# A root-mean-square division moved behind the matrix product, and the rounding of recurrent states moved one round on

**Trace summary.** How to read it: one execution, slowest core, us unless ns; L and a number is a source line. 1 busy time by engine, 2 the same in 40 slices (tenths; PEclk the granted TensorE clock), 3 DMA queues, 4 the chain that set the end, 5 groups by cost and what they waited for, 6 DMA issues and landing times.

```text
span 1583.8 us, 21843 instructions
## 1 busy us (share of the span) xinstructions
PE 1507.2 (95%) x7371; PEld 1197.7 (76%) x7371; DVE 832.4 (53%) x1259; ACT 579.4 (37%) x934; POOL 656.7 (41%) x314
## 2 busy tenths in 40 slices
PE   8999889999999999999889999999999999999997
PEld 6777657778888888878667777666787888888886
DVE  5362185684554636865668423665546556554121
ACT  3423363342322323432774324554233223223222
POOL 4333355344444444434224344443443444444442
PEclk9999989999999999999999999999999999999999
DMA  5523320345555555523223225210232333333332
GB/s 143 154 81 101 93 68 27 120 130 162 163 163 169 157 169 156 153 67 103 63 70 92 68 83 101 36 41 27 72 101 67 93 97 102 93 93 100 92 91 89
DMA packets 285174, 160.24 MB, mean 101 GB/s; under 512 B 44930, under 2 KB 272770, under 8 KB 285114
## 3 DMA queue, kind: packets, MB, share of 16 engines
q1 hardware_dynamic: 285114, 159.46, 35.2%
HBM read 156.78 MB, written 5.80 MB: 103 GB/s over the span
## 4 chain that ended last, share of the span: by engine, by line
PE 46%; issue 36%; POOL 12%; ACT 3%; DVE 2%; DMA 1%; POOLq 0%; ACTq 0%; SPq 0%; DVEq 0%
PE ps L1863 13%; PE ps L1865 12%; PE ps L1864 12%; POOL WL L644 11%; PE ps L2312 2%; PE ps L2120 1%; PE ps L2323 1%; PE ps L2336 1%; PE ps L2149 1%; PE ps L2135 1%; PE ps L2182 1%; ACT WH L755 1%; ACT LP L923 0%; ACT LP L1145 0%; DVE LP L1450 0%
## 5 line engine op out<-in xcount | busy, mean ns | idle before, releaser
L644 POOL TENSOR_TENSOR WL<-Wraw,WH 128x1024 fp32r<-128x1024 f32 (+2 forms) x239 | 572.0, 2394 | 849.9 <-ACT WH L755 849.9
L1863 PE MATMUL ps<-actH,WH 128*128 128x512 f32 x1256 | 501.2, 399 | 28.1 <-ACT gR L1069 6.6
L755 ACT ACTIVATE WH<-Wraw 128x1024 fp32r<-128x1024 f32 (+2 forms) x239 | 246.1, 1031 | 709.1 <-PE ps L1865 686.0
L1865 PE MATMUL ps<-actH,WL 128*128 128x512 f32 x1256 | 491.5, 391 | 0.0
L1864 PE MATMUL ps<-actL,WH 128*128 128x512 f32 x1256 | 491.4, 391 | 0.0
L1863 PEld LDWEIGHTS ps<-actH,WH 128*128 128x128 f32 x1256 | 237.0, 189 | 96.5 <-issue 16.5
L1865 PEld LDWEIGHTS ps<-actH,WL 128*128 128x128 f32 x1256 | 237.2, 189 | 50.4
L1864 PEld LDWEIGHTS ps<-actL,WH 128*128 128x128 f32 x1256 | 237.5, 189 | 49.2 <-issue 1.9
L1863 PE MATMUL ps<-UH,WH 128*128 128x512 f32 x576 | 228.6, 397 | 10.2 <-DVE T L1717 4.1
L1865 PE MATMUL ps<-UH,WL 128*128 128x512 f32 x576 | 225.6, 392 | 0.0
L1864 PE MATMUL ps<-UL,WH 128*128 128x512 f32 x576 | 225.5, 392 | 0.0
(11 more groups left out here) (267 smaller groups left out, 1472.0 us busy)
## 6 DMA issues: line engine op xcount, KB each, us to landing
Wraw<-in_w_ff SPq DMA_DIRECT2D x64, 512.0 KB, 4.1
Wraw<-in_w_in SPq DMA_DIRECT2D x56, 512.0 KB, 4.0
wada<-in_w_ada SPq DMA_DIRECT2D x64, 384.0 KB, 4.1
Wraw<-in_w_up SPq DMA_DIRECT2D x44, 512.0 KB, 3.8
Wraw<-in_w_down SPq DMA_DIRECT2D x16, 448.0 KB, 3.6
Wraw<-in_w_proj_rnn SPq DMA_DIRECT2D x16, 320.0 KB, 3.1
Wraw<-in_w_proj_mla SPq DMA_DIRECT2D x8, 512.0 KB, 3.8
Wraw<-in_w_out SPq DMA_DIRECT2D x8, 512.0 KB, 3.8
```

What stands on the lines that cost most here:

```text
L644: nc.gpsimd.tensor_tensor(WL[slot][:, 0:kts, :], Wraw[slot][:, 0:kts, :], WH[slot][:, 0:kts, :].bitcast(F32), ALU.subtract).then_inc(s_lo, 1)
L755: A(WH[slot][:, 0:kts, :], Wraw[slot][:, 0:kts, :], ACT.Copy).then_inc(s_hi, 1)
L1863: MM(o, wh, ah, start=first, stop=False)
L1865: return MM(o, wl, ah, start=False, stop=last)
```

**Timings so far.**

| what | value |
|---|---|
| median of 3 runs | 1586.87 us (1584.51 to 1588.91) |
| the profiled execution: its time, its span | 1586.32 us, 1583.8 us |
| TensorE busy | 1507.2 us, 95% of the span, 7371 matmuls |
| VectorE, ScalarE, GpSimd busy | 53%, 37%, 41% |
| 300 to 323 us (norm n2, first two blocks of the network) | TensorE busy 20.10 of 23.00, granted clock 1.00 |
| 380 to 500 us (the network) | TensorE 119.23, VectorE 55.44, ScalarE 31.97 of 120.00, clock 1.00 |
| 757 to 848 us (recurrent rounds) | TensorE 79.36, VectorE 67.48, ScalarE 69.29 of 91.00, clock 0.96 |
| a block of 24 matmuls in the product before n2, from the square of one tile to that of the next | 5.44 us (274.60 to 280.04) |

**Task.**

```python
def hybrid_layer(x, ...):
    ...
    x = x + mix @ w_out
    h2 = rmsnorm(x, norm2_w)                 # x * rsqrt(mean(x*x) + EPS) * norm2_w
    x = x + jnp.square(jax.nn.relu(h2 @ w_ff1)) @ w_ff2        # w_ff1: 1024 x 4096
    return x

def rg_lru(xc, positions, w_a, b_a, w_x, b_x, lru_param):      # width 1280, blocks of 64
    r = jax.nn.sigmoid(xb @ w_a + b_a)
    i = jax.nn.sigmoid(xb @ w_x + b_x)
    log_a = -LRU_C * r * jax.nn.softplus(-lru_param)
    a = jnp.exp(log_a)
    mult = jnp.sqrt(-jnp.expm1(2.0 * log_a))
    a, mult = (0, 1) where positions == 0
    h[t] = a[t] * h[t-1] + mult[t] * i[t] * xc[t]              # a scan over 512 positions
    return h                                                   # h @ w_proj_rnn follows
```

**Modification.** The network's input is no longer multiplied by the reciprocal root mean square: actH and actL are made from xT times norm2_w alone, the first six while the last block of the product before still runs (a new semaphore, out_read, tells which tile of actH it has read). The column sums and the spread are issued between the matmuls of the network's first block pair, whose second block now starts after the first has ended (lag of 8 instead of 4 steps). VectorE copies the spread factors into rstd, takes each hidden block out of PSUM as max(x, 0) times rstd, and ScalarE squares it; before, ScalarE took the ReLU and VectorE squared. In the recurrence the scan writes rTh instead of T, and the split of the two states is issued in the next round, behind each tile's sigmoids and log a.

```diff
                         next_high(1)
                 peeled(act, KT // 2 - 1, body)
                 body(KT // 2 - 1, True)
-            out_squares("n2", gOut, lambda j: ff_high(gFF[0][0], j, 0, 0))
-            norm_highs("n2", KT, lambda k: actH[:, k, :])
+            def gained_high(k):
+
+                act.wait_ge(*((S("out_read"), k + 1) if k < KT - 1 else (s_mm, gOut.n0 + KT)))
+                act.wait_ge(s_ev, gOut.b0 + k + 1)
+                A(actH[:, k, :], xT[:, k, :], ACT.Copy, scale=vec[:, VEC["norm2_w"] + k:VEC["norm2_w"] + k + 1]
+                  ).then_inc(S("norm_high"), 1)
+
+            for b in range(KT - 2):
+                high(gOut, 2 + b, gOut.n0 + 2 + b, landed(gOut, 2 + b))
+                square("n2", b, b % 2, (s_ev, gOut.b0 + b + 1))
+            ff_high(gFF[0][0], 0, 0, 0)
+            square("n2", KT - 2, 0, (s_ev, gOut.b0 + KT - 1))
+            for k in range(KT - 1):
+                gained_high(k)
+            ff_high(gFF[0][0], 1, 0, 0)
+            gained_high(KT - 1)
+            square("n2", KT - 1, 1, (s_ev, gOut.b0 + KT))
             A(cact[:], vec[:, VEC["c_2"]:VEC["c_2"] + KT], ACT.Silu).then_inc(S("c_ready"), 1)
 
             own.done(A(nsp[:, 1, :], vec[:, VEC["lru_param_2"]:VEC["lru_param_2"] + RT], ACT.Abs))
             A(nsp[:, 1, :], nsp[:, 1, :], ACT.Exp, scale=-1.0).then_inc(S("lru_exp"), 1)
 
-            def relu(ph, o, gi, p, j):
-
-                b = 2 * FF_SLOTS * o + 2 * p + (ph.b0 + j)
+            def hid_square(o, gi, p, j):
+
                 f = 2 * KT * o + 2 * p + (KT * gi + j)
-                act.wait_ge(s_mm, 2 * FF_SLOTS * o + 2 * p + (ph.n0 + j + 1))
+                act.wait_ge(S("hid_relu"), f + 1)
                 if not isinstance(f, int) or f >= 2:
-                    act.wait_ge(S("hid_squared"), f - 1)
-                A(T[j][:], ps[:, ph.bank(j), :], ACT.Relu).then_inc(s_ev_act, 1)
+                    act.wait_ge(S("hid_low"), f - 1)
+                A(T[2 + j][:], T[j][:], ACT.Square).then_inc(S("hid_squared"), 1)
 
             def square_high(o, gi, p, j):
                 f = 2 * KT * o + 2 * p + (KT * gi + j)
...
                 A(UH[:, ds(2 * p + (KT * gi + j), 1), :].rearrange("p a t -> p (a t)"), T[2 + j][:], ACT.Copy
                   ).then_inc(S("hid_high"), 1)
 
-            s_ev_act = S("hid_relu")
-
             def ff_group(o):
                 for gi in range(2):
                     one, two = gFF[gi]
...
                     def first(p, one=one, gi=gi):
                         for j in range(2):
                             ff_high(one, j, o, p + 1)
-                            relu(one, o, gi, p, j)
+                            hid_square(o, gi, p, j)
                         for j in range(2):
                             square_high(o, gi, p, j)
                     (repeat if o or gi else peeled)(act, KT // 2 - 1, first)
                     for j in range(2):
                         ff_high(two, j, o, 0)
-                        relu(one, o, gi, KT // 2 - 1, j)
+                        hid_square(o, gi, KT // 2 - 1, j)
                     for j in range(2):
                         square_high(o, gi, KT // 2 - 1, j)
 
...
 
                 act.wait_ge(S("rnn_gated"), t + (j + 1))
                 if not isinstance(t, int) or t > 0:
-                    act.wait_ge(S("rnn_low"), t + (j - 1))
+                    act.wait_ge(S("rnn_tanh"), t + (j - 1))
+                    act.wait_ge(S("rnn_state"), t + (j - 1))
                 A(T[j][:], ps[:, 2 + 2 * j, :], ACT.Sigmoid, bias=bias_at("b_gate_a_2", t, j)).then_inc(S("rnn_sig"), 1)
                 A(T[2 + j][:], ps[:, 3 + 2 * j, :], ACT.Sigmoid, bias=bias_at("b_gate_x_2", t, j)).then_inc(S("rnn_sig"), 1)
 
...
                 marks = []
                 for j in range(2):
                     act.wait_ge(S("rnn_loga"), t + (j + 1))
+                    if not isinstance(t, int) or t > 0:
+                        act.wait_ge(S("rnn_low"), t + (j - 1))
                     A(rA[:, j, :], T[j][:], ACT.Exp).then_inc(S("rnn_a"), 1)
                     A(rTh[:, j, :], T[j][:], ACT.Tanh, scale=-1.0).then_inc(S("rnn_tanh"), 1)
                 for j in range(2):
                     act.wait_ge(S("rnn_m2"), t + (j + 1))
                     A(rTh[:, j, :], rTh[:, j, :], ACT.Sqrt).then_inc(S("rnn_mult"), 1)
                 between()
-                for j in range(2):
-                    act.wait_ge(S("rnn_state"), t + (j + 1))
-                    A(UH[:, ds(t + j, 1), :].rearrange("p a t -> p (a t)"), T[j][:], ACT.Copy).then_inc(S("rnn_high"), 1)
+
+            def rnn_high(t, j):
+
+                act.wait_ge(S("rnn_state"), t + (j + 1))
+                A(UH[:, ds(t + j, 1), :].rearrange("p a t -> p (a t)"), rTh[:, j, :], ACT.Copy).then_inc(S("rnn_high"), 1)
 
             highs(gX, 2, RT // 2 - 1, first=2)
             highs(gGate, 2, 1)
...
                             high(gLat, 1, gLat.n0 + 1, landed(gLat, 1))
                         if rnn:
                             rnn_sigmoids(2 * i, j)
+                        if after_rnn or isinstance(i, int) and i == RT // 2:
+                            rnn_high(2 * i - 2, j)
 
                     def between():
                         high(gGate, 4, 2 * i + (gGate.n0 + 4), landed(gGate, 4, i))
...
             for p in range(PAIRS + 1):
                 a_step(p)
             pair_low("a", PAIRS - 1, actL, actH)
+            def gained_low(k):
+
+                dve.wait_ge(*N("n2", "high", k + 1))
+                V.scalar_tensor_tensor(actL[:, k, :], xT[:, k, :], vcol("norm2_w", k), actH[:, k, :].bitcast(F32),
+                                       ALU.mult, ALU.subtract).then_inc(S("norm_low"), 1)
+
             peeled(dve, KT // 2 - 1, adds(gOut, "n2"))
-            adds(gOut, "n2")(KT // 2 - 1)
-            dve.wait_ge(s_ev, gOut.b0 + KT)
+            for k in range(KT - 2, KT):
+                if k == KT - 1:
+                    for g in range(KT - 2):
+                        gained_low(g)
+                dve.wait_ge(s_mm, gOut.n0 + k + 1)
+                V.tensor_tensor(xT[:, k, :], ps[:, gOut.bank(k), :], xT[:, k, :], ALU.add).then_inc(s_ev, 1)
+                if k == KT - 2:
+                    dve.wait_ge(*N("n2", "squared", k + 1))
+                    dve.wait_ge(*N("n2", "added", k - 1))
+                    V.tensor_tensor(T[5][:], T[5][:], T[0][:], ALU.add).then_inc(S("norm_added"), 1)
+            gained_low(KT - 2)
+            gained_low(KT - 1)
             mean("n2")
-            norm_parts("n2", KT, lambda k: xT[:, k, :], lambda k: vcol("norm2_w", k), lambda k: actL[:, k, :],
-                       lambda k: actH[:, k, :])
+            dve.wait_ge(*N("n2", "spread", 1))
+            own.done(V.tensor_copy(rstd[:], ps[:, 2, :]))
             dve.wait_ge(S("c_ready"), 1)
 
 
...
                     def first(p, h, one=one, gi=gi):
                         for j in range(2):
                             f = 2 * KT * o + 2 * p + (KT * gi + j)
-                            dve.wait_ge(S("hid_relu"), f + 1)
+                            dve.wait_ge(s_mm, 2 * FF_SLOTS * o + 2 * p + (one.n0 + j + 1))
                             if not isinstance(f, int) or f >= 2:
-                                dve.wait_ge(S("hid_low"), f - 1)
-                            V.tensor_tensor(T[2 + j][:], T[j][:], T[j][:], ALU.mult).then_inc(S("hid_squared"), 1)
+                                dve.wait_ge(S("hid_squared"), f - 1)
+                            V.scalar_tensor_tensor(T[j][:], ps[:, one.bank(j), :], 0.0, rstd[:], ALU.max, ALU.mult
+                                                   ).then_inc(S("hid_relu"), 1)
                         for j in range(2):
                             f = 2 * KT * o + 2 * p + (KT * gi + j)
                             dve.wait_ge(S("hid_high"), f + 1)
...
                 for j in range(2):
                     dve.wait_ge(S("rnn_mult"), t + (j + 1))
                     own.done(V.tensor_tensor(rTh[:, j, :], rTh[:, j, :], T[2 + j][:], ALU.mult))
-                    V.tensor_tensor_scan(T[j][:], rA[:, j, :], rTh[:, j, :], 0.0, ALU.mult, ALU.add
+                    V.tensor_tensor_scan(rTh[:, j, :], rA[:, j, :], rTh[:, j, :], 0.0, ALU.mult, ALU.add
                                          ).then_inc(S("rnn_state"), 1)
-                for j in range(2):
-                    dve.wait_ge(S("rnn_high"), t + (j + 1))
-                    u = lambda b: b[:, ds(t + j, 1), :].rearrange("p a t -> p (a t)")
-                    V.tensor_tensor(u(UL), T[j][:], u(UH).bitcast(F32), ALU.subtract).then_inc(S("rnn_low"), 1)
+
+            def rnn_low(t, j):
+
+                dve.wait_ge(S("rnn_high"), t + (j + 1))
+                u = lambda b: b[:, ds(t + j, 1), :].rearrange("p a t -> p (a t)")
+                V.tensor_tensor(u(UL), rTh[:, j, :], u(UH).bitcast(F32), ALU.subtract).then_inc(S("rnn_low"), 1)
 
             def x_round(p):
```

(33 more changed lines are left out.)

**Estimate beforehand.** The prediction took TensorE to bound the kernel, with only its idle time and the work between its products counting. Savings of 4 + 2.5 + 14, about 20 us, gave 1566.5 us, range 1559 to 1576.

**Effect.** Run time went down by 1.4%.

The kernel takes 1565.37 us, the median of four runs (1564.34 to 1566.56), against 1587.89 us for the kernel before, the median of the four runs measured beside it. The ratio is 0.9861, with a 95% interval of 0.9846 to 0.9877. The profiled span fell from 1583.8 to 1562.5 us, by 21.3 us. TensorE's granted clock (the share of full speed that it was given) was 0.985 before and 0.982 after, over the whole span.

What follows compares the result with a forecast made beforehand.

Steps and rivals of the forecast that it cites:

- 4 us at the norm: From the first column sum to the second block's ReLU, before the first network: 22.1 us falls to 18.2, saving about 4.
- 2.5 in the network: Four turns from hidden to output products wait 3.1 us for low parts; a shorter ReLU and square path returns about 2.5.
- 14 in the recurrence: Recurrent rounds, the largest place: savings in three rounds, entry and exit, less 2 us, give 14 us.
- The length of a round of the recurrence: One recurrent round falls from 18.2 to about 14.4 us, ScalarE's round without 3.8 us idle, the same as TensorE's.
- three rounds of 3.7 us: Recurrence: three rounds save 3.7 us each once the rounding of the states moves one round on.
- 1.4 at the entry: Entry of the recurrent rounds: a saving of 1.4 us.
- 3.7 at the exit: Exit of the recurrent rounds: a saving of 3.7 us.
- imperfect meshing: Recurrence: 2 us taken off the summed savings of rounds, entry and exit.
- the wait for the second weight block: At the norm: TensorE waits 2.4 us, as GpSimd makes that block's low half only after the power.
- the third block's wait for VectorE's chain: At the norm: third block waits 1.8 us, its bank now freed by VectorE behind its serial chain on nsp.
- 4 us to spare in the steady rounds: First network's steady rounds: VectorE frees the PSUM banks with some 4 us to spare.
- late banks: First-product rounds: VectorE frees banks late, 14 times 1.5 us, recurrent rounds stay 18.2: about 1600 us; chance of slower 0.03.

**Why the prediction held.**

The prediction was 1566.5 us, from 4 us at the norm, 2.5 in the network and 14 in the recurrence; measured were 1565.37 us and, in the trace, 4.6, 3.9 and 13.3 us. The three places and the main mechanism were right. The length of a round of the recurrence was wrong, the network's gain was put too small, and TensorE's clock, which the sum left out, carries part of what was measured.

**The main cause: ScalarE's place for the rounding of the recurrent states.** Before, ScalarE waited at the end of each round for the second scan (3.35 us), rounded its state, loaded the sigmoid's table (1.28 us) and only then emptied the PSUM bank that TensorE needed. With the rounding in the next round, ScalarE's round fell from 18.2 to 15.1 us and TensorE ran through the rounds without a gap, busy for 65.30 of 65.30 us. With only ScalarE's rounding put back behind the scan, the round took 19.1 us and the kernel 1581.85 us, 16.5 us more. With the recurrent part alone the kernel took 1577.04 us against 1586.19, and with all but the recurrent part 1577.68 us and a recurrence as long as before.

**The round's length was mis-sized, as VectorE's part in it was left out.** The prediction took 14.4 us, TensorE's own time and ScalarE's round less 3.8 us of idle time, and asked only whether the scan would reach the second sigmoids in time. It did: no sigmoid waited for it. But ScalarE's exponentials now wait for VectorE's subtraction of the states of the round before, 1.21 us, and the round was 15.14 us. VectorE was busy for 14.67 us of it, where before it had been for 13.08 of 18.18: the subtraction, which takes 0.68 us by itself, took 2.90 while GpSimd was making a low half of weights. The Trainium skill, page "SBUF — State Buffer", section "SBUF: two separate sides", says that a VectorE operation with two inputs in SBUF and a GpSimd operation that reads SBUF need the same pair of ports, and that the one that starts first holds it for its whole instruction. The trace agrees with it: GpSimd's operation ran from 778.41 to 780.89 us, the subtraction from 778.54 to 781.44.

**Why the recurrence still gave 13.3 of the 14 us.** TensorE lost nothing in the rounds. Behind them it waited 2.94 us for a low half of weights, where it had waited 1.00 and 0.52 before; that ScalarE's longer round causes this wait is argued and was not tested. The prediction's terms (three rounds of 3.7 us, 1.4 at the entry, 3.7 at the exit) add up to 16.2 us. The 2 us that it took off for imperfect meshing had no source in the trace; it was near the 2.94 us by luck. Of the 13.3 us about 8.7 were idle time of TensorE. The other 4.5 or so were its busy time on the same matmuls, which fell from 131.60 to 127.07 us: before, the granted clock had dropped behind the waits of 3.50 us (0.91 in the round from 790.82 us, 0.81 from 826 to 835), and after it stayed at 1.00. The prediction counted whole rounds and so had both in its sum; a sum over the listed waits alone would have come out too small.

**At the norm the terms came out nearly as worked out.** The prediction put 2.4 us on the wait for the second weight block, whose low half GpSimd makes behind the power, and 1.8 us on the third block's wait for VectorE's chain. Measured were 2.27 and 1.49 us. The stretch from the first column sum to the third block fell from 21.85 to 17.23 us, 4.6 and not 4.

**The turns were under-sized.** The prediction expected 2.5 us from the four turns, as the path from the last hidden block to its low part gets shorter. The waits fell from 3.1 to 0.6 us, and with nothing but ReLU and square exchanged between the engines they fell alike. The whole network gained 3.9: a wait of 0.4 us for weights went too. Of the remaining 1.0 us some 0.7 lie at the turns as well, in gaps that no list of waits shows: before, two more matmuls behind a turn started 0.34 us after the one in front of them (at 543.67 and 544.01 us, for one), where 0.23 is usual. The rest stays open.

**The price of VectorE in front of the banks.** The prediction gave 4 us to spare in the steady rounds and named late banks as the way to a slower kernel. No steady round waited: the only wait for VectorE's ReLU is the 1.49 us in front of the third block. With the exchange alone and the norm in its old place, though, that first wait was 4.93 us, and the kernel took 1588.89 us, slightly slower than before.

**What the sum left out: TensorE's clock.** Equal waits were followed by a drop in one kernel and not in another. Behind the wait of 2.27 us at the norm the clock stayed at 1.00 with the whole change; with all but the recurrent part it fell to 0.68 over 5 us behind 2.28 us, and the stretch took 18.7 instead of 17.2 us. With the recurrent part alone the recurrence took 132.9 us, 1.9 more than with both, most of it again a drop of the clock. So some 3 of the 21 us in the trace hang on two drops that did not come, and that they did not is luck. Behind the recurrence the luck evened out: the changed kernel took 690.5 us to the end and the kernel before 691.0, though only the one before had a drop (0.73) behind a wait of 3.10 us. The medians bound the luck of the whole: the profiled execution of the changed kernel was the fastest of four, 1 us below their median. Each part alone gave 9.2 and 8.5 us, together 17.7, where both gave 20.8; that difference is no larger than the uncertainty of the medians.

**What to carry to other kernels.**

Look for an in-order engine that waits for the newest result in front of an instruction that frees a buffer of the bottleneck; move the work on that result one round on, and leave the freeing where it was. Subtract the idle time from such an engine's round to bound the gain. Then add up every other engine's busy time in that round, with the stretched durations and not the short ones: the next limit can be an engine that had time to spare before. A factor that is the same for all features of a position can be multiplied in behind the product, as the result leaves PSUM, and also behind a ReLU if it is positive. The bottleneck can then start on its input before the factor is known; what then empties PSUM must not stand behind other serial work.

**What the runs showed of the hardware.**

Equal waits of TensorE, 1.94 and 3.10 us at the same two places, left the granted clock at 1.00 in one kernel and brought 5 us windows down to 0.66 and 0.78 in another, whose only difference lay hundreds of microseconds earlier. Over the six profiled kernels the wait of 1.94 us was followed by a drop in one, and the wait of 3.10 us in five. So the worth of a change of a few microseconds can be partly hidden, or added to, by clock drops behind waits that the change left alone.

VectorE's operations with two inputs in SBUF stretch beside GpSimd: the scan from 1.22 to 3.30 us, the product before it from 0.69 to 2.82, the subtraction into UL from 0.68 to 2.90. The operation that takes a hidden block out of PSUM and multiplies it with rstd took 0.69 us every time (32 times, 0.68 to 0.69), while the square that it replaced on VectorE had taken 1.9 on the mean.
